# A hybrid decoder step: three of eight decode requests move from the attention into the merge

**Trace summary.** How to read it: one execution, slowest core, us unless ns; L and a number is a source line. 1 busy time by engine, 2 the same in 40 slices (tenths; PEclk the granted TensorE clock), 3 DMA queues, 4 the chain that set the end, 5 groups by cost and what they waited for, 6 DMA issues and landing times. The chain is left out here.

```text
span 6087.9 us, 56011 instructions
## 1 busy us (share of the span) xinstructions
PE 4932.3 (81%) x18452; PEld 2873.6 (47%) x18452; DVE 2492.4 (41%) x5070; ACT 978.7 (16%) x1926; POOL 46.3 (1%) x60
## 2 busy tenths in 40 slices
PE   7878787877189589998988787878761895899989
PEld 3444443465046446663443444434640564466643
DVE  0166635454954411114111766355448544111141
ACT  0011121013412300000010111200134123000000
POOL 0000000000000100000000000000000001000000
PEclk9866678965589689999998666789665996999999
DMA  3146645211000121102021566451110001211010
GB/s 112 35 151 213 204 140 195 61 29 36 0 27 4 26 83 42 42 2 70 33 84 35 173 209 202 152 181 50 31 32 11 16 4 26 83 42 42 33 39 33
DMA packets 451150, 454.34 MB, mean 75 GB/s; under 512 B 229981, under 2 KB 267918, under 8 KB 450776
## 3 DMA queue, kind: packets, MB, share of 16 engines
q1 hardware_dynamic: 375592, 444.38, 23.0%
q10 hardware_dynamic: 73728, 2.13, 0.6%
q0 software_dynamic: 1536, 4.20, 0.2%
HBM read 430.52 MB, written 25.20 MB: 75 GB/s over the span
## 5 line engine op out<-in xcount | busy, mean ns | idle before, releaser
L1892 PE MATMUL PS<-xT,wg 128*128 128x344 f32 x2304 | 693.5, 454 | 13.6 <-DMA Y<-in_w_a_dram 13.6
L1892 PEld LDWEIGHTS PS<-xT,wg 128*128 128x128 f32 x2304 | 439.6, 191 | 243.4 <-DMA Y<-in_w_a_dram 13.8
L339 PE MATMUL PS<-pf_w,xT 128*128 128x512 f32 (+3 forms) x1152 | 424.4, 521 | 10.0 <-DMA pf_w<-in_w_in_dram 10.0
L339 PE MATMUL PS<-pi_w,xT 128*128 128x128 f32 (+7 forms) x1440 | 311.4, 370 | 10.6 <-DMA pi_w<-in_w_in_dram 10.6
L1734 DVE SCALAR_TENSOR_TENSOR cv<-uT,cwT,cv 128x1024 f32<-128x1024 f32 x240 | 307.7, 1282 | 6.1
L339 PEld LDWEIGHTS PS<-pf_w,xT 128*128 128x128 f32 (+1 forms) x1152 | 196.6, 195 | 219.4 <-issue 209.1
L339 PE MATMUL PS<-pu_w,xT 128*128 128x512 f32 (+1 forms) x576 | 269.1, 627 | 13.2 <-DMA pu_w<-in_w_in_dram 13.2
L548 PE MATMUL PS<-kT,qT 64*128 64x512 f32 (+3 forms) x384 | 234.4, 734 | 36.8 <-DVE fx_nc L624 36.8
L339 PEld LDWEIGHTS PS<-pi_w,xT 128*128 128x128 f32 (+1 forms) x1440 | 213.4, 198 | 89.8 <-issue 68.0
L1990 PE MATMUL PS<-wo,mT 128*128 128x512 f32 (+1 forms) x576 | 249.6, 596 | 4.3 <-PEq L131 4.3
L1023 DVE TENSOR_TENSOR kga<-kga,qda 128x1024 f32<-128x1024 f32 x192 | 233.5, 1216 | 11.3 <-DMA kga<-in_cache_fox_kv_dram 10.9
(11 more groups left out here) (404 smaller groups left out, 6704.4 us busy)
## 6 DMA issues: line engine op xcount, KB each, us to landing
kga<-in_cache_fox_kv_dram SPq DMA_DIRECT2D x384, 256.0 KB, 3.2
vga<-in_cache_fox_kv_dram SPq DMA_DIRECT2D x384, 256.0 KB, 3.8
kgb<-in_cache_fox_kv_dram SPq DMA_DIRECT2D x128, 256.0 KB, 3.3
vgb<-in_cache_fox_kv_dram SPq DMA_DIRECT2D x128, 256.0 KB, 3.9
wg<-in_w_in_dram SPq DMA_DIRECT2D x10, 2048.0 KB, 8.1
kp<-in_cache_dsa_idx_k_dram SPq DMA_DIRECT2D x512, 32.0 KB, 1.7
xt<-out_dram SPq DMA_DIRECT2D x16, 512.0 KB, 4.4
pf_w<-in_w_in_dram SPq DMA_DIRECT2D x4, 2048.0 KB, 10.2
```

Of the source, the lines that this page charges most:

```text
L339: ins = pe.matmul(PS[0:r, j % 4, 0:w], xT[:, k, cols(t)], wb[c % 2][:, k, 0:w], start=(k == 0), stop=(k == KT - 1))
L1892: ins = pe.matmul(PS[:, 2 * (j % 4), 0:TC], wg[q % 2][:, k, fs], xT[:, k, ts], start=(k == 0), stop=(k == KT - 1))
```

**Old kernel.**

- time, median of 3 (lowest to highest): 6105.36 us (6097.62 to 6123.66)
- the profiled execution: its time, its span: 6089.85 us, 6087.9 us
- granted TensorE clock, mean: 0.816 of full

**Computes.**

```python
def _fox_attend(q, k, v, cq, ck, q_pos, k_pos):        # branch A, "FoX"
    s = jnp.einsum('bqhd,bkhd->bhqk', q, k).astype(jnp.float32) * (DH_A ** -0.5)
    s = s + jnp.transpose(cq, (0, 2, 1))[..., :, None] - jnp.transpose(ck, (0, 2, 1))[..., None, :]
    s = jnp.where(k_pos[None, :] <= q_pos[:, None], s, -jnp.inf)
    p = jax.nn.softmax(s, axis=-1)
    return jnp.einsum('bhqk,bkhd->bqhd', p.astype(v.dtype), v)
...
# a decode request (inside _sample_layer): its keys and values come from the pages of its past
past_kv = c_fox_kv[page_table].reshape(Bd, P, 2, H_A, DH_A)
kv_all = jnp.concatenate([past_kv, kv_a.astype(past_kv.dtype)], axis=1)
ya = _fox_attend(qa, kv_all[:, :, 0], kv_all[:, :, 1], cum[:, P:], cum, pos, kpos).reshape(Bd, T, W_A)
...
def _merge(x, p, ya, yb, yc, ga, gb, gc, mg, wl):
    ua = jnp.einsum('bte,ed->btd', ya * jax.nn.silu(ga), wl['w_a'])
    ub = jnp.einsum('bte,ed->btd', yb * jax.nn.silu(gb), wl['w_b'])
    uc = jnp.einsum('bte,ed->btd', yc * jax.nn.silu(gc), wl['w_c'])
    gates = jax.nn.sigmoid(mg)
    m = gates[..., :D_MODEL] * ua + gates[..., D_MODEL:2 * D_MODEL] * ub + gates[..., 2 * D_MODEL:] * uc
    mix = jnp.einsum('btd,de->bte', m, wl['w_out'])
    ...
```

**Change tried.** Requests 5, 6 and 7 leave the FoX attention, which keeps 0, 1 and 2; the GLU projection again has two (3 and 4). The three are woven into the first 48 of merge's 72 jobs. For this merge takes the branches in the order B, C, A, since A's decode columns are ready only when the requests are; the multiplication of these columns by their gate moves from the stage before merge into the 49th job. Merge's weights come in 12 blocks of 256 columns in place of 6 of 512, and its PSUM buffers are three deep in place of four, which leaves bank 7 to the decode. The page buffers of the three requests lie where w_out will be, so w_out is loaded after them. The forget sums (SFX) stay in memory through the layer; to make room a scratch tile of the indexer moves into Y, and an unused tile goes.

```diff
-        def fox_decode(l, SFX, yT, bs, tag):
+        def fox_decode(l, SFX, yT, bs, tag, room=None):
...
             def bg(c):
-                kg = [sb(c, f"kg{tag}{i}", [P, PG, W]) for i in range(R)]
-                vg = [sb(c, f"vg{tag}{i}", [P, VG, W]) for i in range(VR)]
+                if room is None:
+                    kg = [sb(c, f"kg{tag}{i}", [P, PG, W]) for i in range(R)]
+                    vg = [sb(c, f"vg{tag}{i}", [P, VG, W]) for i in range(VR)]
+                else:
+                    kg = [room[:, i, :].rearrange("p (g w) -> p g w", g=PG) for i in range(R)]
+                    vg = [room[:, R + 2 * i:R + 2 * i + 2, :].rearrange("p a (g w) -> p (a g) w", g=2) for i in range(VR)]
...
-        def gate_decode(yTd, oa, ya, yb):
+        def gate_decode(oa, yb):
...
-                    a, b = ya[:, :, cols(NT)], yb[:, :, cols(NT)]
-                    dv.tensor_tensor(a, a, yTd[:, :, :], ALU.mult).then_inc(S("gd_y"), 1)
+                    b = yb[:, :, cols(NT)]
...
-        def merge(l, xT, yT, mT, wo, Y):
+        def merge(l, xT, yT, mT, wo, Y, yTd, bg):
 
             TC = TOK // 3
-            jobs = [(hf, br, f, c) for hf in range(2) for br in range(3) for f in range(4) for c in range(3)]
-            JQ = len(jobs) // 6
+            order = [1, 2, 0]
+            jobs = [(br, hq, f, c) for br in order for hq in range(4) for f in range(2) for c in range(3)]
+            JQ = len(jobs) // 12
+            LAST = 8 * JQ
             brw = [io["w_a"], io["w_b"], io["w_c"]]
+            n_fox = len(FOX_B[2])
             with stage() as c:
-                wg = [sb(c, f"wg{i}", [P, KT, 512]) for i in range(2)]
-                wu = [Y[:, 4 * i:4 * i + 4, :] for i in range(2)]
+                wg = [sb(c, f"wg{i}", [P, KT, 256]) for i in range(2)]
                 sg = [Y[:, NT, 0:TC], sb(c, "sg", [P, TC])[:, :]]
+                W_ = Weave(bg(c))
                 block = c.enter_context(nc.Block())
...
+                    def load(q):
+                        br, hq = order[q // 4], q % 4
+                        c0 = MG + br * D + hq * 256
...
-                        sp.dma_start(wg[q % 2][:, :, :], io["w_in"][l, :, c0:c0 + 512].rearrange("(k p) n -> p k n", p=P)) \
+                            return
+                        sp.dma_start(wg[q % 2][:, :, :], io["w_in"][l, :, c0:c0 + 256].rearrange("(k p) n -> p k n", p=P)) \
                             .then_inc(S(f"mg_w{q % 2}"), 16)
-                        sp.dma_start(wu[q % 2][:, :, :], brw[br][l, :, hf * 512:hf * 512 + 512]
+                        sp.dma_start(wu[q % 2][:, :, :], brw[br][l, :, hq * 256:hq * 256 + 256]
                                      .rearrange("(k p) n -> p k n", p=P)).then_inc(S(f"mg_w{q % 2}"), 16)
+
+                    load(0)
+                    load(1)
+                    for j in range(LAST):
+                        if j % JQ == 0 and j >= JQ:
+                            sp.wait_ge(S("mg_u"), j)
+                            load(j // JQ + 1)
+                        W_.at("sp", sp, j + 1, LAST)
+                    W_.end("sp", sp)
+                    for q in range(9, 12):
+                        sp.wait_ge(S("mg_u"), (q - 1) * JQ)
+                        load(q)
+                        if q == 9:
+                            sp.wait_ge(S("fd_y"), n_fox)
                             sp.dma_start(wo[:, :, :], io["w_out"][l].rearrange("(k p) n -> p k n", p=P)) \
                                 .then_inc(S("mg_wo"), 16)
                     sp.wait_ge(S("mg_wo"), 16)
...
+                @block.gpsimd
+                def _(pool):
+                    W_.end("pool", pool)
...
-                    for j, (hf, br, f, c) in enumerate(jobs):
+                    for j, (br, hq, f, c) in enumerate(jobs):
...
-                        if j >= 4:
-                            pe.wait_ge(S("mg_prod"), j - 3)
+                        if j >= 3:
+                            pe.wait_ge(S("mg_prod"), j - 2)
                         for k in range(KT):
-                            ins = pe.matmul(PS[:, 2 * (j % 4), 0:TC], wg[q % 2][:, k, fs], xT[:, k, ts],
+                            ins = pe.matmul(PS[:, 2 * (j % 3), 0:TC], wg[q % 2][:, k, fs], xT[:, k, ts],
...
+                        if j == LAST + 2:
+                            pe.wait_ge(S("mg_ya"), 1)
                         for k in range(4):
-                            ins = pe.matmul(PS[:, 2 * (j % 4) + 1, 0:TC], wu[q % 2][:, k, fs], yT[br][:, k, ts],
+                            ins = pe.matmul(PS[:, 2 * (j % 3) + 1, 0:TC], wu[q % 2][:, k, fs], yT[br][:, k, ts],
                                             start=(k == 0), stop=(k == 3))
                         ins.then_inc(S("mg_u"), 1)
+                        if j < LAST:
+                            W_.at("pe", pe, j + 1, LAST)
...
-                        act.activation(sg[j % 2], PS[:, 2 * (j % 4), 0:TC], ACT.Sigmoid).then_inc(S("mg_s"), 1)
+                        act.activation(sg[j % 2], PS[:, 2 * (j % 3), 0:TC], ACT.Sigmoid).then_inc(S("mg_s"), 1)
+                        if j < LAST:
+                            W_.at("act", act, j + 1, LAST)
...
-                    for j, (hf, br, f, c) in enumerate(jobs):
-                        a = mT[:, hf * 4 + f, c * TC:(c + 1) * TC]
+                    for j, (br, hq, f, c) in enumerate(jobs):
+                        if j == LAST:
+                            dv.wait_ge(S("fd_y"), n_fox)
+                            dec = yT[0][:, :, cols(NT)]
+                            dv.tensor_tensor(dec, dec, yTd[:, :, :], ALU.mult).then_inc(S("mg_ya"), 1)
+                        a = mT[:, hq * 2 + f, c * TC:(c + 1) * TC]
                         s = sg[j % 2]
                         dv.wait_ge(S("mg_u"), j + 1)
                         dv.wait_ge(S("mg_s"), j + 1)
-                        dv.tensor_tensor(a if br == 0 else s, PS[:, 2 * (j % 4) + 1, 0:TC], s, ALU.mult) \
...
-                        if br == 0:
+                        if br == order[0]:
                             dv.tensor_copy(s[:, 0:1], a[:, 0:1]).then_inc(S("mg_acc"), 1)
                         else:
                             dv.tensor_tensor(a, a, s, ALU.add).then_inc(S("mg_acc"), 1)
                         dv.wait_ge(S("mg_acc"), j + 1)
+                        if j < LAST:
+                            W_.at("dv", dv, j + 1, LAST)
...
                     yTd = sb(c, "yTd", [P, 4, DB])
+                    SFX = sb(c, "SFX", [P, DB, NG, H])
                     y = [sb(c, "ya", [P, 4, TOK])]
...
-                        with ExitStack() as f:
-                            SFX = sb(f, "SFX", [P, DB, NG, H])
-                            fox(l, xT, Y, SFX, yTd, y[0])
-                            gate_turn("ga", Y, y[0])
-                            glu(l, xT, Y, uT, ud, cwT, cb, [fox_decode(l, SFX, yTd, FOX_B[1], "b")])
+                        fox(l, xT, Y, SFX, yTd, y[0])
...
+                        glu(l, xT, Y, uT, ud, cwT, cb, [fox_decode(l, SFX, yTd, FOX_B[1], "b")])
...
-                    gate_decode(yTd, oa, y[0], y[1])
+                    gate_decode(oa, y[1])
                     mT = sb(c, "mT", [P, KT, TOK])
                     wo = sb(c, "wo", [P, KT, D])
-                    merge(l, xT, y, mT, wo, Y)
+                    merge(l, xT, y, mT, wo, Y, yTd, fox_decode(l, SFX, yTd, FOX_B[2], "c", wo))
...
-        FOX_B = [list(range(0, 6)), [6, 7]]
+        FOX_B = [[0, 1, 2], [3, 4], [5, 6, 7]]
```

More of the change, by code:

```diff
@@ L1047, in program, with index_prompt @@
         OFF = [P * b * (b + 1) // 2 for b in range(NT + 1)]
-        def index_prompt(qT, kiT, wi, pen, free, bg):
+        def index_prompt(qT, kiT, wi, pen, free, Y, bg):
             jobs = [(b, h) for b in range(2, NT) for h in range(H)]
@@ L1055, in index_prompt @@
                 junk = spare[:, SEQ + 11 * P:2 * SEQ + 11 * P]
-                eq = sb(c, "eq", [P, SEQ])
+                eq = Y[:, 0:2, :].rearrange("p t n -> p (t n)")
                 lo, hi, t_, cn, rng, gf, most = [sb(c, f"ix_{n}", [P, NB])
@@ L1401, in bg @@
             def bg(c):
-                tri = sb(c, "ltri", [P, RW])
                 own = sb(c, "lown", [P, P])
@@ L1842, in _ @@
                     W_.end("dv", dv)
-        def merge(l, xT, yT, mT, wo, Y):
+        def merge(l, xT, yT, mT, wo, Y, yTd, bg):
             TC = TOK // 3
-            jobs = [(hf, br, f, c) for hf in range(2) for br in range(3) for f in range(4) for c in range(3)]
-            JQ = len(jobs) // 6
+            order = [1, 2, 0]
+            jobs = [(br, hq, f, c) for br in order for hq in range(4) for f in range(2) for c in range(3)]
+            JQ = len(jobs) // 12
+            LAST = 8 * JQ
             brw = [io["w_a"], io["w_b"], io["w_c"]]
+            n_fox = len(FOX_B[2])
             with stage() as c:
-                wg = [sb(c, f"wg{i}", [P, KT, 512]) for i in range(2)]
-                wu = [Y[:, 4 * i:4 * i + 4, :] for i in range(2)]
```

(39 more changed lines are left out.)

**After the run.** New time over old: 0.9637, so faster.

The changed kernel takes 5889.88 us (median of 4, 5855.97 to 5898.85) against 6101.49 us before: a ratio of 0.9637, 95% interval 0.9591 to 0.9683.

The account below looks back on a forecast made before the run. Attention was taken as bound by its block-by-block chain through TensorE and VectorE, merge by TensorE. Gain 120 us less cost about 60 gives 60 us a layer, 120 in all: 5985 us, range 5900 to 6070.

Parts of the forecast that it names:

- Six requests cost the attention about 245 us: FoX attention, per layer: six requests cost 64 x (9.3 - 4.75) = 290 us, less some 45 us for log-forget rows.
- 9.3 us a block: FoX attention with decode: 49 blocks take 456 us, 9.3 us each, against 4.75 us in the sparse attention without decode.
- the 45 us: FoX attention: estimated time of the log-forget rows that only this attention has, subtracted from the 290 us for six requests.
- Half of it, 120 us, is gained by taking out three: FoX attention, per layer: removing three of six requests gains half of their cost, 120 us.
- 117 us of VectorE stand ahead of the next score reduction: FoX attention, per layer: three requests' 3 x 16 slots of 1.22 + 1.22 us on VectorE precede the next score reduction.
- Merge takes in 31 us of value matmuls: Merge, TensorE, per layer: value matmuls add 10 us a request, 31 us for three.
- And 28 us of waits for values: Merge, TensorE: waits for values cost 28 us, a third of the projection's 33.2 us per 80 records.
- The pace itself: Merge: slots are paced more slowly than in the projection, reckoned at 4.5 us against 3.
- If its clock falls in merge, the kernel ends slower: Merge: TensorE's clock falls to 0.64, adding 83 us a layer, 6270 us; slower by over 0.5% had chance 0.08.

**Why the prediction was right in direction and too small.**

The main cause of the gain: the three requests cost the FoX attention 148.5 us a layer and cost merge 41.4. Twice the difference is 214 us; the medians moved by 212. In the attention more came back than half of what six requests cost, because at the looser pace TensorE no longer waited for late loads of values (52.7 us a layer before, 0 after). Where the attention's time goes is read from TensorE in layer 1, with six requests (before), three (after) and none (the changed kernel with the decode left out of the attention and merge). Busy time is added up by the lines of the trace, and the rest is the difference:

| TensorE in the FoX attention, us | six | three | none |
|---|---|---|---|
| length | 562.6 | 414.2 | 304.1 |
| matmuls of the decode | 90.1 | 42.6 | 0 |
| the rest of its busy time, the attention's own matmuls | 365.2 | 332.3 | 289.6 |
| idle time | 107.3 | 39.3 | 14.5 |
| of it, waits for values | 52.7 | 0 | 0 |
| granted clock | 0.65 | 0.71 | 0.83 |

- *"Six requests cost the attention about 245 us."* Near, by luck: without decode the attention took 305 us in place of 563, so six cost 258. But the forecast extended 9.3 us a block, read in the densest stretch, to all 64 blocks (595 us, measured 563), and it held the attention's own length to be that of the sparse one, 304, plus 45 for the log-forget rows: 349 us, measured 305. The two errors, 33 and 44 us, nearly cancel. No run shows the 45 us: from first to last score reduction the sparse attention takes 277 us and this one 305 without decode, and the 304 us window of the sparse one already held more than that.
- *"Half of it, 120 us, is gained by taking out three."* This is the step that failed: 148.5 us were gained, where half of the measured cost is 129. The table shows which part did not halve. Of the cost of six, the decode's matmuls are 90 us and the longer own matmuls 76 (365.2 - 289.6); with three they are 43 each, near a half. The idle time that the decode adds is 93 us with six and 25 with three, and there lies the excess over the half: the waits for values went from 52.7 us to nothing.
- *Why: the pace.* A slot is one step of the woven work. Six requests are 122 slots over 64 blocks, 1.9 a block; three are 74 (each stream has a run-in and a run-out), 1.16 a block. With the three woven in at the old pace of 1.9 the attention took 469 us in place of 414.5. So the three cost 164 us at the old pace, 2.2 a slot like the 2.1 of the six (258 / 122), and 110 at the new one, 1.5 a slot: taking slots away gave 258 - 164 = 94 us, the looser pace 54.
- *How the pace acts.* A load of values cannot be issued until one of two buffers is free and the key loads ahead of it are out. By the program's slots, two groups of values meet between the same two blocks 11 times in the old attention and twice in the new one; TensorE waited for values 52.7 us and 0. With the loads of values left out of the old kernel, its attention fell by 55 us; with them left out at both paces, the price of the dense pace fell from 55 to 19 us. Most of that came as shorter matmuls at a higher granted clock and not as the waits themselves: in the old kernel the clock rose from 0.65 to 0.71 and TensorE's busy time fell by 45 us, its idle time by 11. The Trainium skill says on the page "TensorE: Matmul & The Clock Gate", section "HAM oscillation — how this bites in real kernels", that waits for DMA between bursts of matmuls throttle TensorE again; this case agrees as far as the rise from 0.65 to 0.71 for the same matmuls goes. Idle time in total is no guide to the clock here: with VectorE's key work halved, TensorE's idle time fell from 107 to 75 us and the clock only went from 0.65 to 0.66.
- *"117 us of VectorE stand ahead of the next score reduction."* They do, but only a third of this is the price: with 100 us of it taken out of the old kernel the attention fell by 34 us. The forecast read VectorE's wait ahead of the score reductions (137.5 us in the old attention, for TensorE) as part of the chain; it meant that VectorE had slack, and grew to 184.5 us when VectorE's work was cut.
- *"Merge takes in 31 us of value matmuls."* Near: 27.4 us, and 4.1 us of small matmuls behind them that had no term. *"And 28 us of waits for values."* Mis-sized: TensorE waited 4.5 us for them, and its whole idle time in merge rose by 5.6 us (2.1 to 7.7). The pace itself was read rightly, one slot in 4.6 us (338 us for 74). But the pace in time does not set the wait: at the same 4.6 us a slot the three requests waited 25.7 us for values when woven into the attention at the old pace, with two groups between two steps 5 times there as in merge. The loads took as long to land in merge as in the old attention, a median of 3.7 us. What differs is the stage: a job of merge is 504 / 72 = 7.0 us of matmuls, a block of the attention 305 / 64 = 4.8 us of a chain between engines. That this is the reason is argued, not shown.
- *"If its clock falls in merge, the kernel ends slower."* It did not: 1.00 before and after. VectorE was busy 194.5 of 543.5 us, and no wait of TensorE in merge was for VectorE.
- *The smaller weight blocks, the branch order and three PSUM buffers* were given no price, and have none that shows: merge without decode took 504.2 us in the new form and 503.9 in the old.

The mis-sized terms make (148.5 - 120) + (59 - 41.4) = 46 us a layer, 92 in all, and the forecast missed by 95.

What stays open: what brings the attention's clock down from 0.83 to 0.71 where TensorE does not wait for values (the own matmuls then take 43 us longer), what the 19 us of the dense pace without loads are, and why merge waits so little.

**What to carry to other kernels.**

Price background work that is woven between the steps of a stage by slots and by slots per step, not by unit of work: at a looser pace the slots that remain can get cheaper too (2.2 to 1.5 us here), where at the old pace uses of a double-buffered load came too close together. When half of such work is taken out, halve the time that it computes, but look at the waits by themselves: here they did not halve, they went. The same requests at the same 4.6 us a slot cost 164 us between the blocks of a chain through several engines and 41 us under a stage with one busy engine in long jobs, little more than their own time there. Where an engine still waits for another in the loop, shortening its work gives back only a part: a third here.

**What the runs showed of the hardware.**

A value matmul record of 8 by 512 took a mean of 849 ns in the old attention, 817 in the new one, and 594 in merge at the clock of 1.00. Such records overlap (eight of them stand in 1.90 us of the timeline): 192 kept TensorE busy for 24.3 us net in merge, 127 ns each, and for 34.8 us in the new attention. Leaving the loads of values out of the old attention took 45 us of waits away and brought 34 of other waits, and still gained 56 us in layer 1, 45 of them as shorter matmuls at 0.71 in place of 0.65. And the attention's length itself moved with the clock in one program: at the loose pace without loads the first layer took 414.4 us at 0.71 and the second 402.6 us at 0.74.
